# Four adds of the widest pooling group on GpSimd instead of VectorE, from the third tile on

### Which function is being tuned?

```python
B_WINDOWS = (2, 4, 8, 16)          # 4 channel groups of 128
def multiscale_pool(z, w_pool, pool_scale):
    ...
        win_sum = cs[:, w:w + s] - cs[:, 0:s]          # centred window [i-h, i+h)
        r = (win_sum / count[None, :, None] - zg).astype(z.dtype)
        outs.append(jnp.einsum('bsc,cd->bsd', r, w_pool[gi]))
def mixer_ab(...):
    hcomb = jnp.einsum('bsd,de->bse', x, w_in)
    u = gelu(hcomb[..., :512]); v = gelu(hcomb[..., 512:1024]); z = hcomb[..., 1024:]
    a = chunk_spatial_gate(u, v, g_v, w_s, b_s)
    b = multiscale_pool(z, w_pool, pool_scale)
    return jnp.einsum('bse,ed->bsd', jnp.concatenate([a, b], axis=-1), w_out)
def trunk(...):
    for layer in range(DEPTH):
        x = x + rmsnorm(mixer(rmsnorm(x, g[0])), g[1])
        x = x + rmsnorm(swiglu(rmsnorm(x, g[2])), g[3])
```

### What was edited?

From the third tile on (t >= 2, 11 of the 13 tiles) the four adds of group 3 (window 16) are instructions of GpSimd; the adds of the other groups and the multiply-subtract of every group stay on VectorE. Buffers and values are the same.

```diff
             for g in range(4):
                 k = g % 2
-                tt(Pt[:, k, 1:TW], Zt[:, g, 1:TW], Zt[:, g, 0:TW - 1], ALU.add, TW, bZ[g], bP[k])
+                peng = "pool" if g == 3 and t >= 2 else "dve"
+                tt(Pt[:, k, 1:TW], Zt[:, g, 1:TW], Zt[:, g, 0:TW - 1], ALU.add, TW, bZ[g], bP[k], eng=peng)
                 if g >= 1:
-                    tt(Qt[:, k, 2:TW - 1], Pt[:, k, 1:TW - 2], Pt[:, k, 3:TW], ALU.add, TW, bP[k], bQ[k])
+                    tt(Qt[:, k, 2:TW - 1], Pt[:, k, 1:TW - 2], Pt[:, k, 3:TW], ALU.add, TW, bP[k], bQ[k], eng=peng)
                 if g >= 2:
-                    tt(Pt[:, k, 4:TW - 3], Qt[:, k, 2:TW - 5], Qt[:, k, 6:TW - 1], ALU.add, TW, bQ[k], bP[k])
+                    tt(Pt[:, k, 4:TW - 3], Qt[:, k, 2:TW - 5], Qt[:, k, 6:TW - 1], ALU.add, TW, bQ[k], bP[k], eng=peng)
                 if g == 3:
-                    tt(Qt[:, k, 8:TW - 7], Pt[:, k, 4:TW - 11], Pt[:, k, 12:TW - 3], ALU.add, TW, bP[k], bQ[k])
+                    tt(Qt[:, k, 8:TW - 7], Pt[:, k, 4:TW - 11], Pt[:, k, 12:TW - 3], ALU.add, TW, bP[k], bQ[k], eng=peng)
```

### What does the profiler show before the change?

How to read it: one execution, slowest core, us unless ns; L and a number is a source line. 1 busy time by engine, 2 the same in 40 slices (tenths; PEclk the granted TensorE clock), 3 DMA queues, 4 the chain that set the end, 5 groups by cost and what they waited for, 6 DMA issues and landing times.

```text
span 4005.0 us, 58261 instructions; the slowest of 8 cores (3990.8 to 4005.0 us)
## 1 busy us (share of the span) xinstructions
PE 3903.3 (97%) x19828; PEld 1932.9 (48%) x19828; DVE 1881.0 (47%) x3295; ACT 1723.2 (43%) x2828; POOL 216.2 (5%) x542
## 2 busy tenths in 40 slices
PE   7899999999999999999999999999999999999998
PEld 3344444444444444444444445544445655456655
DVE  6634743463372373454355336345336353363432
ACT  5413534353362362453444345435335444363332
POOL 0000100010010010000000001001001000010000
PEclk9999999999999999999999999999999999999999
DMA  8997779654454454454455456555455565456665
GB/s 264 201 273 207 195 203 207 194 169 152 158 184 151 147 194 152 154 183 151 157 173 173 151 177 199 171 171 173 152 180 190 199 216 195 153 197 203 198 216 187
DMA packets 184657, 738.17 MB, mean 184 GB/s; under 512 B 22416, under 2 KB 29584, under 8 KB 179344
## 3 DMA queue, kind: packets, MB, share of 16 engines
q1 hardware_dynamic: 182768, 708.74, 53.8%
q0 software_dynamic: 1600, 25.69, 4.5%
HBM read 712.33 MB, written 73.40 MB: 196 GB/s over the span
## 4 chain that ended last, share of the span: by engine, by line
PE 92%; DMA 4%; DVE 1%; issue 1%; ACT 1%; SPq 0%; DVEq 0%; POOL 0%; ACTq 0%; POOLq 0%
PE PS L498 92%; DMA XR<-wsrc 2%; DMA RG<-wbf 1%; DMA X<-wsrc 1%; SPq L540 0%; DVE X L516 0%; DVE RG L536 0%; DVE H L516 0%; ACT R L532 0%; DVE GT L516 0%; ACT R L531 0%; DVE ARENA L516 0%; ACT SQC L511 0%; DVE ST L752 0%; DVE GC L527 0%
## 5 line engine op out<-in xcount | busy, mean ns | idle before, releaser
L498 PE MATMUL PS<-XG,RG 128*128 128x512 bf16 (+3 forms) x12624 | 2503.4, 359 | 31.9 <-ACT GT L509 11.1
L498 PEld LDWEIGHTS PS<-XG,RG 128*128 128x128 bf16 x12624 | 1234.6, 98 | 1267.1 <-issue 47.9
L498 PE MATMUL PS<-ARENA,RG 128*128 128x512 bf16 (+2 forms) x4784 | 974.5, 363 | 2.1 <-DMA RG<-wbf 2.1
L498 PEld LDWEIGHTS PS<-ARENA,RG 128*128 128x128 bf16 x4784 | 468.8, 98 | 487.8 <-issue 7.7
L511 ACT ACTIVATE SQO<-PS 128x512 bf16<-128x512 f32 (+2 forms) x416 | 234.7, 565 | 816.2 <-PE PS L498 797.3
L516 DVE TENSOR_TENSOR SQO<-SQO 128x512 bf16<-128x512 bf16 (+2 forms) x364 | 147.0, 404 | 847.1 <-ACT SQO L511 832.4
L516 DVE TENSOR_TENSOR ARENA<-PS,GT 128x512 bf16<-128x512 f32 (+2 forms) x366 | 236.7, 647 | 561.5 <-PE PS L498 494.8
L511 ACT ACTIVATE GT<-PS 128x512 f32<-128x512 f32 (+2 forms) x384 | 216.0, 564 | 644.7 <-PE PS L498 643.4
L511 ACT ACTIVATE H<-PS,CST 128x512 f32<-128x512 f32 (+2 forms) x416 | 269.8, 651 | 7.1 <-PE PS L498 4.8
L516 DVE TENSOR_TENSOR H<-H,R 128x1024 f32<-128x1024 f32 (+2 forms) x208 | 231.1, 1138 | 87.6 <-ACT R L532 87.6
L536 POOL COPY EC<-GT 128x2 f32<-128x2 f32 x312 | 126.2, 405 | 2446.3 <-DVE GT L516 1832.7
(11 more groups left out here) (108 smaller groups left out, 1701.1 us busy)
## 6 DMA issues: line engine op xcount, KB each, us to landing
RG<-wbf SPq DMA_DIRECT2D x696, 512.0 KB, 3.6
RG<-wbf SPq DMA_DIRECT2D x196, 704.0 KB, 4.7
RG<-wbf SPq DMA_DIRECT2D x104, 768.0 KB, 5.3
y<-X SPq DMA_DIRECT2D x36, 512.0 KB, 7.6
XR<-xin SPq DMA_DIRECT2D x64, 264.0 KB, 5.5
wbf<-RG SPq DMA_DIRECT2D x27, 512.0 KB, 10.4
CB<-wsrc SPq DMA_DIRECT2D x13, 1024.0 KB, 14.0
wbf<-wsrc POOLq DMA_DIRECT2D x26, 512.0 KB, 7.6
```

The lines of the kernel that those rows point to most:

```text
L498: return lambda e: e.matmul(out, lhsT, rhs, start=start, stop=stop)
```

### How long did it take before?

| what | value |
|---|---|
| time, three runs | 4202.37 us median, 4013.15 to 4757.7 |
| profiled execution: its time, and span of the slowest core | 4006.51 us, 4005.0 us |
| spans of the 8 cores | 3990.8 to 4005.0 us |
| PE busy | 3903.3 us, 97% |
| DVE, ACT, POOL busy | 1881.0 (47%), 1723.2 (43%), 216.2 us (5%) |
| chain of waits that ended last | PE 92%, DMA 4%, DVE 1% |
| mean of a POOL copy 128x2 f32 (EC<-GT), x312 | 405 ns |

### Did it help?

Change in run time: -0.47%.

| | before | after |
|---|---|---|
| time, median of 6 runs | 4107.76 us | 3991.63 us |
| lowest to highest | 4008.56 to 4757.7 us | 3990.9 to 4539.64 us |
| ratio | | 0.9953, 95% interval 0.9942 to 0.9964 |
| profiled execution, span of the slowest core | 4005.0 us | 3994.4 us |
| granted clock of the cores, mean | 0.991 to 0.992 | 0.992 to 0.993 |

The ratio leaves out the executions in which the cores of one die run at a lower granted clock, whatever the kernel; they make the medians and the upper ends of the table. What remains is a gain of 0.47%, by the ratio 4009 x 0.0047 = 19 us. It is small, and clear of the noise.

What follows compares the result with a forecast made beforehand. The prediction took TensorE alone to bound the kernel where the change acts. Its sum was 4006.5 us, minus 0 for the gain, plus a few for a later multiply-subtract: about 4010 us, range 3990 to 4200.

Steps and rivals of the forecast that it cites:

- a sum of 0 for the gain: Whole kernel: none of VectorE's saved time is on the path to the end, so the gain in the sum is 0.
- No wait there can be shortened: Pooling of one tile and `mix` behind it: TensorE alone bounds, busy 18.00 of 18.00 and 12.00 of 12.00 us.
- four adds per tile come off VectorE: Pooling in 11 tiles: four adds of about 0.69 us leave VectorE in each.
- some 9 us to spare: One tile: R's last write starts at 1758.5 us, TensorE reads at 1768.5 us, so making R earlier gains 0.
- The size of the load: VectorE over 11 tiles: the change takes off 11 x 4 x 0.69 = 30 us at most.
- The way to slower: GpSimd's adds take 6 us each, chain 24.0 against 15.1 us; TensorE waits 9 us in 11 tiles: about 4105 us.
- the 3.8 us at which TensorE would have had to wait: Four adds on GpSimd in one tile: 15.1 us are left, 3.8 us each; the add was taken to be below that.

### Why was the prediction wrong?

Forecast was no change, about 4010 us, with a sum of 0 for the gain. Measured was a gain of 0.47% (ratio 0.9953, interval 0.9942 to 0.9964; 3991.6 us).

**The main cause.** The build-time scheduler works with prices, and with four adds fewer on VectorE it gave one product of VectorE an earlier place in three stages. In each of them VectorE works on two tiles: on `mix`, eight instructions of layer 0 for tile 9, 10 or 11, and on the convolution of the tile before it (`cin`, layer 1). The first product `CB` of that convolution, its gate times its sum, stood behind the block of `mix`, in tile 9 within it, and now stands ahead. That product frees the buffer into which ScalarE copies the next gate out of a PSUM bank, and TensorE had waited for that bank, 3.4, 3.4 and 4.3 us on the slowest core. Those waits are gone, and these three tiles are 15.3 us shorter in the traces, mean of the eight cores. It is the order and not the work: with the new order and all adds back on VectorE the kernel ran at 0.9943 of the time before; with the old order and the adds on GpSimd at 1.0004; with nothing moved, and only that product and the two after it made urgent in the three stages, at 0.9957.

**Step by step.**

- "No wait there can be shortened" is the step that failed. That TensorE is the only limit was read from one tile, in which it has no gap, and carried over to all 11. Between 840 and 2055 us, with three tiles of full width, the changed kernel gained nothing indeed, not 0.01 us on any core. But in that tile, and in all of tiles 3 to 8, the product `CB` stood ahead of `mix` already (in the tile looked at it starts at 1759.1 us, `mix` at 1763.0 us). In tiles 9 to 11 it did not. TensorE's waits for ScalarE's copy of the gate between 2600 and 3300 us added up to 11.3 us, and that row was in the trace of the kernel before. In these stages one of the two tiles or both have 384 positions instead of 512, but that alone makes no wait: tile 8 has 384 too, and TensorE is busy there for 60.00 of the 60 us from 2380 to 2440 us.
- The step that four adds per tile come off VectorE, and that their result R, which TensorE reads, has some 9 us to spare, was right for the tile looked at: R is now written 3.1 us earlier and is read no earlier against its surroundings. But the argument followed only the data that the adds make. What counted was an instruction that has nothing to do with them except its place in the same queue.
- The term for what the change moves was missing altogether. The forecast took the order of the queues as given, though it is computed from the very prices that the change alters.
- The size of the load was wrong too, without harm: 30 us were to come off VectorE, and it is busy for 1883.2 us against 1881.0 us.
- The way to slower did not occur: the adds on GpSimd took 0.8 to 1.8 us, against the 3.8 us at which TensorE would have had to wait.
- That the new order is the better one is luck: the change did not aim at it. In tile 12 it did the opposite. Before, TensorE waited 4.2 us there for another product of VectorE; in the changed kernel `CB` stands behind `mix` in that tile, and TensorE waits 4.3 us for the gate's copy, the same wait that tiles 9 to 11 lost.
- The measured time is inside the forecast range of 3990 to 4200 us, but by no merit of the reasoning: nothing in the sum leads below 4006.5 us.

Two things stay open. The timed gain, 14 to 23 us by the interval, and the 15.3 us of the traces agree, but the start of the program, where weights are fetched and cast, differs by up to 10 us from core to core and hides anything smaller. And the product's place alone, without ScalarE's two copies changing places behind it, was not tried. The rows of the kernel before allow an estimate. In tile 9 the gate's copy waited 4.13 us for the product and stood behind no other copy, so there the place alone does it. In tiles 10 and 11 it stood behind the copy of the next chunk, which waited 4.52 and 4.65 us for `mix`, and then waited only 0.47 and 0.45 us for the product; there both have to change.

### What carries over to other kernels?

Where a program orders its queues from a cost model, every change of a price or an engine is a change of order for all engines: compare the queues before explaining a difference by the work that was moved, and part the two by ordering with one assignment and running with the other. Read the bottleneck engine's waits over the whole span and not in one representative tile; here they lay in three tiles that the one looked at did not resemble. And where an engine waits for a buffer, look at what stood ahead of the freeing instruction in its queue: here its place in the queue was worth the whole gain, and moving the work nothing.

### What did the runs show of the hardware?

An add on GpSimd made some of VectorE's instructions beside it wait. In the tile at 1742 to 1772 us of the changed kernel, GpSimd's and VectorE's timelines:

```profile
1746.01 1.10 POOL L516 TENSOR_TENSOR ARENA<-ARENA 128x527 f32<-128x527 f32 x1 [251.28 <-DVE MV L516]
...
1753.15 1.79 POOL L516 TENSOR_TENSOR ARENA<-ARENA 128x513 f32<-128x513 f32 x1
```

```profile
1746.11 1.05 DVE L516 TENSOR_TENSOR NM<-ST 128x16 f32<-128x16 f32 x1
...
1753.73 2.36 DVE L527 SCALAR_TENSOR_TENSOR R<-ARENA 128x512 bf16<-128x512 f32 x2
```

The little addition `NM<-ST` starts 0.1 us after GpSimd's add and ends 0.05 us after it: 1.05 us, where the same took 0.18 us before. Over the whole kernel VectorE's groups by form (busy us, mean ns), of the changed kernel:

```profile
L527 DVE SCALAR_TENSOR_TENSOR R<-ARENA 128x512 bf16<-128x512 f32 x32 | 27.0, 858 | 0.0
L516 DVE TENSOR_TENSOR ARENA<-ARENA 128x521 f32<-128x521 f32 x11 | 9.5, 866 | 0.0
```

and of the kernel with the same order and the adds on VectorE:

```profile
L531 DVE SCALAR_TENSOR_TENSOR R<-ARENA 128x512 bf16<-128x512 f32 x32 | 21.4, 684 | 0.0
L520 DVE TENSOR_TENSOR ARENA<-ARENA 128x521 f32<-128x521 f32 x18 | 12.4, 694 | 0.0
```

The means rise from 684 to 858 ns and from 694 to 866 ns. The product `GT<-PS,GC`, which has one operand in PSUM, keeps its 0.69 us (0.68 to 0.69 us in the three of 512 positions that overlap an add of GpSimd). So VectorE's busy time did not fall although 44 instructions left it. The Trainium skill, SBUF — State Buffer, section "Who interferes with whom", says that a VectorE instruction with two inputs in SBUF contends with a GpSimd instruction that reads SBUF, for ports that are held as an exclusive lock. By that rule the little addition cannot end before GpSimd's add beside it, and this trace agrees (it ends at 1747.16 us, the add at 1747.11 us).

The clock did not react alike on all cores. In the kernel before, all cores had the gap of tile 10 (TensorE was busy for 46.3 to 46.6 of the 50 us from 2985 to 3035 us), and over this stretch the granted clock was 1.00 on cores 0, 2 and 6, 0.97 on cores 1, 3 and 7, and 0.93 on cores 4 and 5. The change was worth 3.5 us there on the first three, 5.0 to 5.1 us on the next three and 6.2 us on the last two: the idle time alone, or that and a stretch at 1.2 GHz behind it.
